# Queries as a row projection in the recurrence, keys behind the normed input, 42 late modulation pieces among keys and values

## The diff under test

The four query units leave the front. The queries of the own tokens become a block of the recurrence's filling steps like the other projections: a row product (unit Q), a turn into feature layout (TQ), the convolution of width 4 there in four steps on VectorE (TQ, QC1 to QC3), SiLU and squares on ScalarE (QS), sums of squares (SQ). The first key unit stands right behind the normed input. Of the 48 late modulation pieces 42 are multiplied among the seven units of keys and values that stand before the recurrence, six a unit, one behind each of six k steps; one burst (A2) is left. The gates and the sums of squares of the keys are made as rows, four quarters of 128 tokens on four strips of 32 partitions, and turned into token layout by products in the last of the seven units. The norms of the keys and the decay of the first group are made behind that. The low parts of the input are made by VectorE instead of GpSimd. The 16 first modulation pieces get places of their own and the first weight pieces no longer wait for them. The filling steps use every step of the recurrence, where two of 18 were left out. The diff is cut to its core.

```diff
 WA, WB = 3, 4
 OWN = -(-TP // (NCORES - 1))
-R = OWN + WA - 1
+R = OWN + WB - 1
 W0 = NS - R
 NQ = 2
-QW = NQ * CH + WB - 1
-Q0 = NS - QW
 S0 = NS - TS
 LEVELS = 6
...
+SQ = 128
 C_PB, C_PC, C_PH, C_Q, C_K, C_V, C_Z, C_AB, C_GA, C_GB = 0, 1024, 2048, 3072, 4096, 5120, 6144, 7168, 7184, 8208
@@ -66,10 +65,10 @@
 V_FILL = {0: 2, 1: 1, 2: 1, 3: 1, 4: 1, 5: 1, 6: 1}
-FILL = {i: 1 for i in range(STEPS) if i not in (11, 15)}
-ADA_UNITS = range(3, 9)
+FILL = {i: 1 for i in range(STEPS)}
+KV_UNITS = range(4, 11)
+ADA_PER_UNIT = 6
 ADA_BURST = 6
-TAIL_POOL = ()
...
-    MIX_BLOCK = {"PC": B_PC, "PH": B_PH, "PB": B_PB, "Z": B_Z, "GA": B_GA, "GB": B_GB}
+    MIX_BLOCK = {"Q": B_Q, "PC": B_PC, "PH": B_PH, "PB": B_PB, "Z": B_Z, "GA": B_GA, "GB": B_GB}
     V_UNITS = ("QKV11",)
-    MIX_UNITS = ("PC", "A2", "PH", "A3", "TPCH", "PB", "A4", "Z", "A5", "TPB", "GA", "A6", "TSZ", "A7", "GB")
+    MIX_UNITS = ("Q", "A2", "TQ", "PC", "PH", "SQ", "TPCH", "PB", "Z", "TPB", "GA", "TSZ", "GB")
+    TURNS = [u for u in MIX_UNITS if u[0] == "T"]
+    LAST_ADA = "A2"
...
-    for pr in range(12):
+    for pr in range(4, 12):
         stream += [(WEIGHT, pr // 4, 2 * (pr % 4) + e) for e in range(2)]
-        if pr in ADA_UNITS:
-            stream += [(ADA, next(late)) for _ in range(2)]
+        if pr in KV_UNITS:
+            stream += [(ADA, next(late)) for _ in range(ADA_PER_UNIT)]
...
+    use_order = []
+    for pr in range(4, 12):
+        at = pos_of_unit(pr, 0)
+        use_order += [at + j for j in ((2, 3, 0, 4, 5, 6, 7, 1) if pr in KV_UNITS else (0, 1))]
+    use_order += range(len(use_order), N_PIECES)
...
-        n = sum(in_pool(j) == in_pool(f) for j in range(f + 1))
-        eng.wait_ge(S["lo_pool" if in_pool(f) else "lo_done"], n)
...
-        for m in range(2 * KT):
+        def first_ada(m):
             j, k = divmod(m, KT)
             r = ADA_FIRST[j]
-            if m >= ADA0:
-                sp.wait_ge(S["ada_used"], ada0_place(m) + 1)
-            sp.dma_start(ada0_w[:, ada0_place(m), :], ada_v[:, k, r * D:(r + 1) * D]).then_inc(ada0_full[ada0_place(m)], 16)
+            sp.dma_start(ada0_w[m][:, :], ada_v[:, k, r * D:(r + 1) * D]).then_inc(ada0_full[m // 2], 16)
         def load(i):
             j = raw_before[i]
             if i < RAW:
-                sp.wait_ge(S["ada_used"], i + 1)
+                pass
...
+        for m in range(KT):
+            first_ada(m)
+        load(0)
+        for m in range(KT, 2 * KT):
+            first_ada(m)
+        for i in range(1, N_PIECES):
             load(i)
...
-        for f in range(KT):
-            pool.wait_ge(S["h_hi"], f + 1)
-            pool.tensor_tensor(hn_lo[:, f, :], xT[:, f, :], hn_hi[:, f, :].bitcast(F32), ALU.subtract).then_inc(S["h_split"], 1)
+        pool.wait_ge(S["h_ready"], KT)
+        pool.tensor_copy(own_h[:, :, :], xT[:, :, W0:NS]).then_inc(S["own_copied"], 1)
         pool.wait_ge(S["row_a"], 3)
-        for e in range(2):
-            pool.dma_start(gate_g[e].rearrange("c m i -> m c i"),
-                           rows[e:H:2, :].rearrange("p (c i) -> p c i", c=NCH)).then_inc(S["gates_spilled"], 16)
...
+        for q in range(4):
+            for e in range(2):
+                pool.dma_start(gate_g[e, 2 * q:2 * q + 2].rearrange("c m i -> m c i"),
+                               rows[32 * q + e:32 * q + H:2, :].rearrange("p (c i) -> p c i", c=2)).then_inc(S["gates_spilled"], 16)
+            pool.dma_start(gate_e[0, 2 * q:2 * q + 2].rearrange("c h i -> h c i"),
...
         for g in range(len(GROUPS)):
             for i in range(STEPS):
...
...
-            pe.wait_ge(ada0_full[ada0_place(m)], 16 if m < ADA0 else 32)
-            ada_products((B1, B0)[j], ada0_w[:, ada0_place(m), :], 0, k, k == 0, k == KT - 1).then_inc(S["ada_used"], 1)
+            pe.wait_ge(ada0_full[m // 2], 32)
+            ada_products((B1, B0)[j], ada0_w[m], 0, k, k == 0, k == KT - 1).then_inc(S["ada_used"], 1)
             if m == 2:
                 turn_tokens()
-            elif m == KT + 1:
+            elif m == KT - 1:
...
             u = f"QKV{pr}"
-            c = slice(Q0, NS) if pr < 4 else slice(0, NS)
             if k == 0:
                 unit_start(u)
             w = piece(pos_of_unit(pr, k // 4))
-            if pr < 4:
-                pe.wait_ge(S["h_ready"], k + 1)
-                h = (xT[:, k, c],)
-            else:
-                pe.wait_ge(S["h_split"], k + 1)
-                h = (hn_hi[:, k, c], hn_lo[:, k, c])
+            pe.wait_ge(S["h_split"], k + 1)
+            h = (hn_hi[:, k, :], hn_lo[:, k, :])
             for t in range(2):
-                last = exact(pair(u)[:, t, 0:c.stop - c.start], in_parts([p[:, k % 4, t * P:(t + 1) * P] for p in w], h),
+                last = exact(pair(u)[:, t, :], in_parts([p[:, k % 4, t * P:(t + 1) * P] for p in w], h),
...
+        n_ada = ADA_PER_UNIT * len(KV_UNITS)
+        def early_ada(at):
+            i = stream.index((ADA, 2 * KT + at))
+            r, ka = divmod(at, KT)
+            ada_products(B0, piece(i)[0], r, ka, at == 0, at == n_ada - 1).then_inc(S["w_used"], 1)
         def qkv_unit(pr):
             for k in range(KT):
                 qkv_step(pr, k)
+                if 1 <= k <= ADA_PER_UNIT:
+                    early_ada(ADA_PER_UNIT * (pr - KV_UNITS[0]) + k - 1)
...
-            if pr in ADA_UNITS:
-                if pr == ADA_UNITS[0]:
-                    pe.wait_ge(S["h_ready"], 1)
-                for e in range(2):
-                    at = 2 * (pr - ADA_UNITS[0]) + e
-                    i = stream.index((ADA, 2 * KT + at))
-                    r, ka = divmod(at, KT)
-                    ada_products(B0, piece(i)[0], r, ka, at == 0, at == 2 * len(ADA_UNITS) - 1).then_inc(S["w_used"], 1)
-                if pr == ADA_UNITS[-1]:
-                    T_.matmul(B1[:, 0:2], ident[:, :], ident[:, 0:2], start=True, stop=True).then_inc(S["ada_part"], 1)
+                if k == 3 and pr == KV_UNITS[-1]:
+                    token_rows()
+            if pr == KV_UNITS[-1]:
+                T_.matmul(B1[:, 0:2], ident[:, :], ident[:, 0:2], start=True, stop=True).then_inc(S["ada_part"], 1)
...
             for k in range(KT):
-                last = T_.matmul(B2[0:NAB, :], ab_w[:, k, :], xT[:, k, :], start=(k == 0), stop=(k == KT - 1))
+                for q in range(4):
+                    last = T_.matmul(B2[32 * q:32 * q + 32, 0:SQ], ab_w[:, k, :], xT[:, k, q * SQ:(q + 1) * SQ],
+                                     start=(k == 0), stop=(k == KT - 1))
             last.then_inc(S["ab_ready"], 1)
...
-            pe.wait_ge(S["sq_ready"], n + 1)
-            hp, p = divmod(n % KT, 2)
-            for c in range(NQ if n < KT else NCH):
-                src = squares(n)[:, c * CH:(c + 1) * CH]
-                at = (32 if n < KT else 0) + HP * c + hp
-                last = T_.matmul(B3[64 * p:64 * p + 64, at:at + 1], src, ones[:, 0:1], start=True, stop=True)
+            m = n - KT
+            pe.wait_ge(S["sq_ready"], m + 1)
+            for q in range(4):
+                last = T_.matmul(B3[32 * q:32 * q + 32, 0:SQ], one_col[:, 23 - m:55 - m], sq[:, n % 2, q * SQ:(q + 1) * SQ],
+                                 start=(m == 0), stop=(m == KT - 1))
             last.then_inc(S["ss_done"], 1)
...
             pe.wait_ge(S["row_a"], 3)
-            pe.wait_ge(S["beta_masked"], 1)
...
+            pe.wait_ge(S["norm_rows"], 1)
+            pe.wait_ge(S["nln_done"], 1)
+            for y, (tile, first) in enumerate(((rows, 0), (row_b, H), (row_g, 0), (row_n, H))):
+                for e in range(2):
+                    for p in range(2):
+                        sel = ident[:, :].rearrange("p (q r) -> p q r", q=4)[:, :, first + p:first + H:2]
+                        side, at = (1 - p if y == 3 else p), 32 * y + 16 * e
+                        last = T_.matmul(B2[64 * side:64 * side + 64, at:at + 16].rearrange("p (q h) -> p q h", q=4),
+                                         tile[:, e * CH:(e + 1) * CH], sel, start=True, stop=True)
...
-        for pr in range(11):
+        for pr in KV_UNITS:
             qkv_unit(pr)
-            if pr == 3:
+            if pr == KV_UNITS[0]:
                 gate_rows()
-                for n in range(KT):
-                    square_sums(n)
-            elif pr == 6:
-                token_rows()
         pe.wait_ge(S["tok_done"], 1)
...
-                src, of = {"TPCH": (pch, "PH"), "TPB": (pb, "PB"), "TSZ": (sz, "Z")}[u]
+                src, of = {"TQ": (tA, "Q"), "TPCH": (pch, "PH"), "TPB": (pb, "PB"), "TSZ": (sz, "Z")}[u]
                 taken(pe, of)
                 turn(src, pair(u)).then_inc(S["turned"], 1)
+            elif u == "SQ":
+                pe.wait_ge(S["q_ready"], 1)
+                for p, hp, h, b, o in heads:
+                    for c in range(NQ):
+                        last = T_.matmul(pair(u)[b, 0, HP * c + hp:HP * c + hp + 1], q_sq[:, hp, c, p, :], ones[:, 0:1],
```

(172 more changed lines are left out.)

192 lines of the change are left out of this document (83 added, 109 removed).

## The program it belongs to

```python
mod = c_act @ ada_w + ada_b                  # 1024 -> 6 x 1024; final_ada_w gives 2 x 1024 more
hn = rmsnorm(x, norm1_g) * (1 + sc1) + sh1
pb, pc, ph, q, k, v, z, a, bb, ga, gb = split(hn @ w_in)
ya = (pb * dwconv3(pc * ph)) @ w_a_out
q, k, v = split(silu(conv4([q, k, v])))
q = l2norm(q) * HEAD_K ** -0.5
k = l2norm(k)
g = -exp(a_log) * softplus(a + dt_bias)
beta = sigmoid(bb)
o, s_new = gated_delta_rule(q, k, v, g, beta, s0)   # 8 chunks of 64 tokens, one after another
yb = (rmsnorm(o, out_norm_g) * silu(z)) @ w_b_out
x = x + gt1 * ((sigmoid(ga) * ya + sigmoid(gb) * yb) @ w_o)
hn = rmsnorm(x, norm2_g) * (1 + sc2) + sh2
x = x + gt2 * (square(relu(hn @ w_ff1)) @ w_ff2)
y = rmsnorm(x, final_norm_g) * (1 + scf) + shf
```

## The kernel as it stood

| what | us |
|---|---|
| time, median of 3 runs | 572.25 (569.4 to 574.85) |
| the profiled execution, span of its slowest core | 565.4 |
| spans of the 8 cores in it | 555.0 to 565.4 |
| TensorE busy | 497.0 |
| VectorE busy | 321.6 |
| ScalarE busy | 225.3 |
| GpSimd busy | 71.7 |
| DMA, all engines, over the span | 226 GB/s, 127.55 MB |

### Profiler output for the unedited kernel

The page is one execution under the profiler, slowest core; times in us unless marked ns, Lnnn a source line. Parts: engine busy times, 40 slices in busy tenths (PEclk is TensorE's granted clock), DMA queues, the critical chain, the costliest instruction groups (busy, mean ns, idle before and its releaser), DMA issues.

```text
span 565.4 us, 11298 instructions; the slowest of 8 cores (555.0 to 565.4 us)
## 1 busy us (share of the span) xinstructions
PE 497.0 (88%) x4801; PEld 319.6 (57%) x4801; DVE 321.6 (57%) x449; ACT 225.3 (40%) x350; POOL 71.7 (13%) x133
## 2 busy tenths in 40 slices
PE   0756979999999899999799998989989769999993
PEld 0514937778778664546445464555555446666651
DVE  0007653465578746613383227313779989988793
ACT  4733442464355112000101030021388568877671
POOL 6406200020000320041004200320011000000000
PEclk9966898989999899999799999999999889999998
DMA  8997580554463029599647967789479999999960
GB/s 218 319 311 226 164 247 0 153 167 150 149 224 102 31 88 345 172 231 319 248 140 220 313 190 276 189 245 352 151 227 276 333 333 329 323 328 341 338 234 22
DMA packets 46911, 127.55 MB, mean 226 GB/s; under 512 B 4409, under 2 KB 19138, under 8 KB 46862
## 3 DMA queue, kind: packets, MB, share of 16 engines
q1 hardware_dynamic: 43524, 121.06, 66.6%
q0 software_dynamic: 1664, 4.52, 3.0%
q10 hardware_dynamic: 1674, 1.26, 1.0%
HBM read 125.88 MB, written 0.94 MB: 224 GB/s over the span
## 4 chain that ended last, share of the span: by engine, by line
PE 55%; DVE 18%; DMA 16%; issue 5%; ACT 4%; SPq 1%; DVEq 0%; ACTq 0%
PE gp L680 31%; DMA raw<-in_w_ff 6%; DMA ada_w<-in_ada_w 6%; DVE w_lo L1356 6%; PE dp L866 4%; DMA raw<-in_w_in 4%; PE dp L680 3%; DVE acc L1396 3%; PE gp L698 3%; PE dp L875 2%; ACT w_hi L1111 2%; DVE xT L1381 2%; PE dp L877 2%; PE dp L912 1%; PE dp L900 1%
## 5 line engine op out<-in xcount | busy, mean ns | idle before, releaser
L1356 DVE TENSOR_TENSOR w_lo<-raw,w_hi 128x1024 fp32r<-128x1024 f32 x104 | 123.2, 1219 | 47.4 <-ACT w_hi L1111 46.4
L1111 ACT ACTIVATE w_hi<-raw 128x1024 fp32r<-128x1024 f32 x104 | 107.0, 1055 | 50.6 <-DMA raw<-in_w_in 24.8
L680 PE MATMUL gp<-raw,own_h 128*76 128x512 f32 x192 | 94.6, 615 | 4.8 <-issue 2.5
L1508 DVE TENSOR_TENSOR mm<-mm,dp 128x256 f32<-128x256 f32 x36 | 13.7, 418 | 83.6 <-PE dp L877 83.6
L680 PE MATMUL gp<-hn_hi,w_hi 128*128 128x512 f32 x128 | 54.0, 422 | 1.0 <-DVE w_lo L1356 1.0
L680 PE MATMUL gp<-hn_lo,w_hi 128*128 128x512 f32 x128 | 52.4, 410 | 0.0
L680 PE MATMUL gp<-hn_hi,w_lo 128*128 128x512 f32 x128 | 52.4, 409 | 0.0
L1204 ACT ACTIVATE p<-dp 128x256 f32<-128x256 f32 x20 | 7.8, 389 | 105.8 <-PE dp L866 105.8
L1396 DVE SCALAR_TENSOR_TENSOR acc<-xp,vecs,acc 128x512 f32<-128x512 f32 (+1 forms) x72 | 46.8, 650 | 2.6
L680 PEld LDWEIGHTS gp<-raw,own_h 128*76 128x76 f32 x192 | 24.7, 147 | 36.1 <-issue 31.4
L600 POOL TENSOR_TENSOR nb<-at,lvl 128x512 f32<-128x512 f32 x20 | 25.5, 1282 | 56.0 <-PE dp L866 28.4
(11 more groups left out here) (273 smaller groups left out, 790.5 us busy)
## 6 DMA issues: line engine op xcount, KB each, us to landing
raw<-in_w_in SPq DMA_DIRECT2D x72, 512.0 KB, 7.2
raw<-in_w_ff SPq DMA_DIRECT2D x64, 512.0 KB, 16.0
raw<-in_ada_w SPq DMA_DIRECT2D x32, 512.0 KB, 9.2
ada_w<-in_ada_w SPq DMA_DIRECT2D x16, 512.0 KB, 15.9
raw<-in_final_ada_w SPq DMA_DIRECT2D x16, 512.0 KB, 7.0
raw<-in_w_a_out SPq DMA_DIRECT2D x8, 512.0 KB, 13.2
raw<-in_w_b_out SPq DMA_DIRECT2D x8, 512.0 KB, 4.5
raw<-in_w_o SPq DMA_DIRECT2D x8, 512.0 KB, 13.5
```

The source lines that it names most:

```text
L680: last = T_.matmul(out, lhs, rhs, start=start and n == 0, stop=stop and n == len(pairs) - 1)
L1111: AC(hi_at[part_place[f]], raw_at[raw_place[i]], ACT.Copy).then_inc(S["hi_done"], 1)
L1356: TT(lo_at[p], raw_at[raw_place[SPLIT[f]]], hi_at[p].bitcast(F32), ALU.subtract).then_inc(S["lo_done"], 1)
L1508: last = TT(m, m, cols(dp[:, 2 + t, 0:n * HP * CH], l, t), ALU.add)
```

## Timing with the edit

The edit cost 2.8% of the run time.

The changed kernel took 593.47 us (median of 4 runs, 587.70 to 625.29) against 573.55 us for the kernel before (4 runs); the ratio is 1.028, with a 95% interval of 1.018 to 1.038. It is slower, beyond the spread of the runs. The runs behind the ratio took 589.84 and 587.70 us; the profiled execution (span 595.4 us on core 3) was a disturbed one of 597.1 us, 7 to 9 us above them, so it is read for who waits for whom, and for sizes the kernel with held-back weight pieces, which is nearly the same, stands in the table beside it.

What follows compares the result with a forecast made beforehand. TensorE's queue was taken to bound the kernel where the change acts. The terms -36 +15 +4 -5 +5 +3 +4 gave -10 us, some 5 more made it -15: 557 us, range 545 to 570.

Steps and rivals of the forecast that it cites:

- The earlier start of the keys, 36 us: Front: first key unit starts at about 47 us, where the first query product stood, instead of 83.6; about 36 us off.
- The further 5 us: Less contention from GpSimd, and first pieces landing without waiting for places: some 5 us more off.
- 32 more modulation pieces among the units, 15 us: Seven key and value units: 42 modulation pieces instead of 10, priced at 0.46 us each, add 15 us.
- Row gates 4 us more, square sums 5 less: Gates made as rows cost about 4 us; the smaller square sums give about 5 us back.
- 5 us of stalls from the ring: Units: eight pieces each through six places; a weight split waits for a place freed in the next unit; 5 us added.
- The opposite case that I named: Six places tie each unit to two landings: units 17 us instead of 14, 575 us; no chance of its own given.
- The recurrence, 3 us longer: Chunk recurrence: query steps add 15 us, five bursts leave, 14 us; with query work on VectorE about 3 us longer.
- The 4 us for norms and decays at its start: Start of the recurrence: norms and decays, now made behind the last key unit, add 4 us.
- The end unchanged: Behind the recurrence: the end was to stay unchanged.

## Afterwards

### Why the prediction was wrong

The prediction was 557 us, faster; measured were 593.47 us against 573.55 us for the kernel before, slower by 2.8% in the ratio of the runs.

**The main cause.** The loss is made while the keys and values are computed, by the order of the queues of ScalarE and VectorE together with eight pieces a unit in a ring of six places. In each unit ScalarE has to split a weight piece of the unit after next ahead of copying the finished unit out of PSUM. With six modulation pieces a unit that piece can't be issued before the split of the piece ahead of it has been made, so it has not landed when ScalarE asks for it. The kernel before has the same order with four pieces a unit or fewer, and there ScalarE waited 24.8 us for landings in 5 waits; here it waited 67.8 us for landings in 8 waits, and split, issue, landing, split, copy, convolutions and the next split closed into a loop of 20 to 22 us a unit, longer than TensorE's 16 us. What shows it: with that one split moved behind the convolutions on both engines (the loop is then open), and nothing else, the kernel took 566.84 us, ratio 0.985 to the kernel before instead of 1.028, and the scores started 24.5 us earlier. With nearly all late modulation products left out but the order kept it still took 591.26 us. With the order kept and two modulation pieces a unit instead of six it took 562.62 us. A ring of more places was not tried.

**The earlier start of the keys, 36 us: right in kind, too large.** It was 25.8 us (82.7 to 56.9). I took the old start of the query units, 47 us, as given. The last of the first modulation pieces was used at 52.1 us instead of 44.1; with the following pieces held back it was used at 48.8 us, so up to 3.3 of these 8 us (the same start varies from 49.8 to 52.4 us between kernels) come from pieces that are now under way with it. The further 5 us that I took off for first pieces that no longer wait for places, and for less work on GpSimd, therefore didn't show: those pieces came later and not earlier, and GpSimd's part was not tried by itself.

**32 more modulation pieces among the units, 15 us: mis-sized.** I priced a piece at 0.46 us, from a burst of six. Alone between two groups of 512-column products it takes about 0.77 us: with four fewer pieces a unit (two instead of six, 30 in all) the time from the first key unit to the recurrence's first products (the scores) was 95.9 us against 117.9 with the loop open, 0.73 a piece. With the loop open and the six pieces of a unit put in two runs of three, four changes of product fewer a unit, the scores came another 7.0 us earlier. With the piece's product shrunk to 32x4 each place still cost 0.36 us. The Trainium skill states in "TensorEngine Tiling (Array Packing)", section "Key Properties", that a change of tiling mode drains TensorE; the trace agrees: going from 128*128 products to one of 128*32 and back costs 0.36 us, and the 128*32 product starts 0.33 us behind a 512-column one where a 128*128 product of two columns starts 0.24 us behind it.

**Row gates 4 us more, square sums 5 less.** Neither was measured by itself. In the kernel with two late pieces a unit, which has both, the time from the first key unit to the scores was 95.9 us, against 95.6 in the kernel before with two pieces fewer among them.

**5 us of stalls from the ring: the step that failed.** I had seen that the split of the unit after next waits for a place freed in the next unit, and priced it as a small stall of TensorE. I didn't follow what stands behind that split in ScalarE's queue, the copy that feeds the convolutions and frees the PSUM pair, nor that the issue queue waits for a split that ScalarE makes only after that copy. It cost about 24 us instead of 5. The opposite case that I named, units of 17 us and 575 us in all, was the right place with too small a price: units took 20 to 22 us.

**The recurrence, 3 us longer: near.** It took 237.0 us against 231.2, 5.8 us more; with the split moved it was 235.4. The 4 us for norms and decays at its start were not a cost of their own: in the changed kernel the scores of core 3 started 10 us behind the last unit, but with the split moved 1.1 us behind it on core 6, so that wait came from the same queue order.

**The end unchanged: right**, 148.8 us against 151.0.

With the loop open the change gives 1.5%, less than forecast; with only two late pieces a unit, though the split keeps its place, it gives 2.5%. So the rest of the change, the moved queries and the row products with it, pays as a whole; moving 30 more modulation pieces in front of the recurrence doesn't. One by one they lengthen the time from the first key unit to the scores by 22 us even with the loop open (117.9 - 95.9), in the recurrence they cost 16.7; in runs of three it is 16.4 us (112.3 - 95.9), which is no gain either.

### What to carry to other kernels

When more pieces go through a ring of fixed depth, don't ask only whether the bandwidth carries them: for each engine that frees a place, list what stands behind its wait in its own queue, and go round until you are back. If the list comes back to the freeing of the place, the turn's time, landing included, is the floor of a unit, whatever the busy shares say; the instruction that waits for far-ahead data belongs behind the work that others wait for now. And price a short product at the place where it will stand, between products of another shape, not from a burst of its own kind (here 0.77 us for 0.46).

### What the runs showed of the hardware

- Leaving and returning to 128*128 products for one 128*32 product costs TensorE 0.36 us even if that product has only 4 columns, which is nearly the price of a whole modulation piece in a burst of six (0.46 us). The change of shape is a part of it. At the end of the last unit of the changed kernel a 128*32 product starts 0.33 us behind a 512-column one, but a 128*128 product of two columns only 0.24 us behind it, as another 512-column one does:

```profile
195.19 0.40 PE L671 MATMUL gp<-hn_hi,w_lo 128*128 128x512 f32 x1
195.52 0.64 PE L689 MATMUL dp<-raw,zc 128*32 128x256 f32 x8
...
197.34 0.40 PE L671 MATMUL gp<-hn_hi,w_lo 128*128 128x512 f32 x1
197.58 0.28 PE L762 MATMUL dp<-ident 128*128 128x2 f32 x2
```

- Two kernels with the weight split moved ended at a lower granted clock in their profiled executions. With the six modulation pieces of a unit in two runs of three it was 0.81 to 0.82 from 460 to 550 us on all 8 cores of the profiled execution, and the end took 160.3 us instead of 148.8. With the late modulation products left out it was 0.81 to 0.82 on cores 0, 1, 4 and 5, which took 160 us, and 0.96 to 1.00 on cores 2, 3, 6 and 7, which took 149. TensorE ran the same feed-forward products before and after in all of them, so in an execution with this clock the time saved at the front is lost at the end. It is not on every core of every execution: of the 40 core spans behind the ratio of the kernel with the runs of three, the 20 with a mean clock of 0.926 or more last 556.2 us on average, and the 20 with 0.902 to 0.916 last 565.0. A clock of 0.81 held over 90 us lies between TensorE's two levels of 1.2 and 2.4 GHz. The Trainium skill tells in "TensorE: Matmul & The Clock Gate", section "Seeing it yourself", of a peak-current limiter that takes a whole die to 13/16 of the clock. The 0.81 agrees with 13/16; that whole dies go together doesn't, since in that execution two cores of each die kept their clock, and the measurement decides. What brings the kernel with the runs of three into this state, while the one with six single pieces had 0.96 to 1.00 on all cores in the same stretch, was not tried; that the earlier front does it isn't shown.
